# Moving the weight sums of the seven-product quads of the FFN to GpSimd

## The edit

The three additions of each of the six quads go from VectorE's program into GpSimd's, with the waits that belong to them; shape, operands and order of the additions stay the same. GpSimd's program interleaves them with its four transfers per step. VectorE's step keeps the remainders and the gating.

```diff
+SUM_UNIT = (1, 2, 3, 5, 6, 7)
...
-            for n in range(4 * (NF - 1)):
+            def add_down(n):
                 pool.wait_ge(down_out, n + 1)
                 pool.dma_start(proj[:, :, (n % 4) * NCOL:(n % 4 + 1) * NCOL], down[n % 2][:],
                                accum_op=ALU.add).then_inc(down_added[n % 2], 16)
+
+            def quad_sums(f, i):
+                u = SUM_UNIT[i]
+                r, t, n = f_raw[unit(f, u) % RAWS], sums[sum_buf(f, i)], sum_count(f, i)
+                if (f - 1) * NS + i >= SUMS:
+                    e, j = divmod((f - 1) * NS + i - SUMS, NS)
+                    pool.wait_ge(part_done, part(e + 1, SUM_PART[j]) + 1)
+                elif i == 0:
+                    pool.wait_ge(cmb_split, 4)
+                elif i == 2:
+                    pool.wait_ge(pair_used, G_F0 + 16)
+                pool.wait_ge(f_loaded[unit(f, u) % RAWS], 32 * (unit(f, u) // RAWS + 1))
+                nc.gpsimd.tensor_tensor(t[:, 0:2], r[:, 1:4:2], r[:, 0:1].to_broadcast([P, 2, NCOL]),
+                                        ALU.add).then_inc(sum_a, 1)
+                pool.wait_ge(sum_a, n)
+                nc.gpsimd.tensor_tensor(t[:, 2], t[:, 0], r[:, 3], ALU.add).then_inc(sum_b, 1)
+                pool.wait_ge(sum_b, n)
+                nc.gpsimd.tensor_tensor(t[:, 3], t[:, 2], r[:, 2], ALU.add).then_inc(sum_done, 1)
+
+            quad_sums(1, 0)
+            quad_sums(1, 1)
+            for f in range(1, NF):
+                for i in range(2, NS):
+                    quad_sums(f, i)
+                add_down(4 * f - 4)
+                if f < NF - 1:
+                    quad_sums(f + 1, 0)
+                add_down(4 * f - 3)
+                add_down(4 * f - 2)
+                if f < NF - 1:
+                    quad_sums(f + 1, 1)
+                add_down(4 * f - 1)
...
-            def sum_first(f, i, u):
...
-            def sum_rest(f, i, u):
...
             def feed_forward(f):
-                sum_first(f, 0, 1)
                 low_whole(f, N0, 0)
-                sum_rest(f, 0, 1)
-                sum_first(f, 1, 2)
                 low_three(f, S0W, 1, 0)
...
-                sum_first(f, 2, 3)
                 low_three(f, S1W, 2, 1)
                 low_sums(f, S1T, 1)
-                sum_rest(f, 2, 3)
                 low_three(f, S2W, 3, 2)
                 low_sums(f, S2T, 2)
-                sum_first(f, 3, 5)
                 low_whole(f, N1, 4)
-                sum_rest(f, 3, 5)
...
```

More of the change, by code:

```diff
@@ L254, in sum_buf, with sum_count @@
             return ((f - 1) * NS + i) % SUMS
+        def sum_count(f, i):
+            return (f - 1) * NS + i + 1
         def unit(f, u):
@@ L713, in high_sums @@
             def high_sums(f, p, i):
-                act.wait_ge(sum_done, (f - 1) * NS + i + 1)
+                act.wait_ge(sum_done, sum_count(f, i))
                 slot_free(f, p)
@@ L1160, in low_three @@
             def low_three(f, p, u, i):
-                v.wait_ge(sum_done, (f - 1) * NS + i + 1)
+                v.wait_ge(sum_done, sum_count(f, i))
                 v.wait_ge(part_hi, part(f, p) + 1)
@@ L1223, in feed_forward @@
                     low_acts(f, aT_lo, aT_hi, at[:, 0:2, :])
-                    sum_rest(f, 1, 2)
                 else:
                     low_sums(f, S0T, 0)
-                    sum_rest(f, 1, 2)
                     low_acts(f, aT_lo, aT_hi, at[:, 0:2, :])
-                sum_first(f, 2, 3)
                 low_three(f, S1W, 2, 1)
                 low_sums(f, S1T, 1)
-                sum_rest(f, 2, 3)
                 low_three(f, S2W, 3, 2)
                 low_sums(f, S2T, 2)
-                sum_first(f, 3, 5)
                 low_whole(f, N1, 4)
-                sum_rest(f, 3, 5)
-                sum_first(f, 4, 6)
                 low_three(f, S3W, 5, 3)
                 low_sums(f, S3T, 3)
-                sum_rest(f, 4, 6)
-                sum_first(f, 5, 7)
                 low_three(f, S4W, 6, 4)
                 low_sums(f, S4T, 4)
-                sum_rest(f, 5, 7)
                 low_three(f, S5W, 7, 5)
```

## The computation

```python
hf = _rms_norm(x, ffn_norm_g[l])
x = x + (jax.nn.silu(hf @ w_ffn_gate[l]) * (hf @ w_ffn_up[l])) @ w_ffn_down[l]
```

## The kernel as it stood

| | before |
|---|---|
| time, median | 1638.16 us |
| profiled execution: its time, its span | 1638.1 us, 1636.3 us |
| TensorE matmul busy | 1628.2 us (100%) |
| VectorE busy | 1183.0 us (72%) |
| ScalarE busy | 884.2 us (54%) |
| GpSimd busy | 79.7 us (5%) |
| chain that ended last, by engine | PE 97%, DVE 2% |

### One profiled run, no edit

The page is one execution under the profiler, slowest core; times in us unless marked ns, Lnnn a source line. Parts: engine busy times, 40 slices in busy tenths (PEclk is TensorE's granted clock), DMA queues, the critical chain, the costliest instruction groups (busy, mean ns, idle before and its releaser), DMA issues.

```text
span 1636.3 us, 20500 instructions
## 1 busy us (share of the span) xinstructions
PE 1628.2 (100%) x7412; PEld 1345.8 (82%) x7412; DVE 1183.0 (72%) x1201; ACT 884.2 (54%) x964; POOL 79.7 (5%) x73
## 2 busy tenths in 40 slices
PE   9999999999999999999999999999999999999999
PEld 7888888888888888888888887888888888888887
DVE  5565544554577767655565579999999999999995
ACT  6654544444555554444444564665665666656653
POOL 0000000000011100000000000100100100100101
PEclk9999999999999999999999999999999999999999
DMA  9876556566555555576655566868868868868866
GB/s 335 282 208 193 172 161 181 170 194 191 174 168 166 158 177 167 182 234 193 194 179 186 183 223 203 243 208 252 248 211 249 246 218 243 245 218 246 251 211 177
DMA packets 178002, 341.30 MB, mean 209 GB/s; under 512 B 11792, under 2 KB 16400, under 8 KB 177168
## 3 DMA queue, kind: packets, MB, share of 16 engines
q1 hardware_dynamic: 167056, 319.45, 60.4%
q0 software_dynamic: 10880, 20.97, 7.0%
HBM read 317.31 MB, written 2.10 MB: 195 GB/s over the span
## 4 chain that ended last, share of the span: by engine, by line
PE 97%; DVE 2%; DMA 0%; ACT 0%; issue 0%; SPq 0%; DVEq 0%
PE acc L1284 56%; PE at L1499 8%; PE at L1500 8%; PE at L1501 8%; PE acc L1500 4%; PE acc L1501 4%; PE acc L1499 4%; PE at L1306 2%; DVE sum_rest L1170 1%; PE at L1359 0%; PE at L1344 0%; DMA raw<-in_w_mem_kv 0%; DVE f_raw_rest L1164 0%; DVE sum L1184 0%; ACT f_hi L716 0%
## 5 line engine op out<-in xcount | busy, mean ns | idle before, releaser
L784 DVE TENSOR_TENSOR w_lo<-raw,w_hi 128x1024 fp32r<-128x1024 f32 x332 | 402.8, 1224 | 344.5 <-ACT w_hi L428 342.5
L428 ACT ACTIVATE w_hi<-raw 128x1024 fp32r<-128x1024 f32 x332 | 351.4, 1061 | 424.2 <-PE acc L1284 402.4
L1284 PE MATMUL acc<-w_hi,hT_hi 128*128 128x512 f32 x896 | 354.1, 395 | 0.1
L1284 PE MATMUL acc<-w_hi,hT_lo 128*128 128x512 f32 x896 | 349.1, 390 | 0.0
L1284 PE MATMUL acc<-w_lo,hT_hi 128*128 128x512 f32 x896 | 348.9, 389 | 0.0
L1284 PEld LDWEIGHTS acc<-w_hi,hT_hi 128*128 128x128 f32 x896 | 168.3, 188 | 36.4 <-issue 1.3
L1284 PEld LDWEIGHTS acc<-w_hi,hT_lo 128*128 128x128 f32 x896 | 168.2, 188 | 35.5
L1284 PEld LDWEIGHTS acc<-w_lo,hT_hi 128*128 128x128 f32 x896 | 168.4, 188 | 33.9
L716 ACT ACTIVATE f_hi<-sum 128x2048 fp32r<-128x2048 f32 x60 | 115.3, 1922 | 124.1 <-DVE sum L1191 124.1
L1284 PE MATMUL acc<-w_hi,oT_hi 128*128 128x512 f32 x448 | 176.1, 393 | 1.8 <-DVE oT_lo L803 1.3
L1284 PE MATMUL acc<-w_hi,oT_lo 128*128 128x512 f32 x448 | 174.5, 390 | 0.0
(11 more groups left out here) (215 smaller groups left out, 2207.1 us busy)
## 6 DMA issues: line engine op xcount, KB each, us to landing
raw<-in_w_in SPq DMA_DIRECT2D x208, 512.0 KB, 4.1
f_raw<-in_w_ffn_down SPq DMA_DIRECT2D x88, 512.0 KB, 4.7
f_raw<-in_w_ffn_gate SPq DMA_DIRECT2D x80, 512.0 KB, 4.0
f_raw<-in_w_ffn_up SPq DMA_DIRECT2D x80, 512.0 KB, 5.1
proj<-down POOLq DMA_DIRECT2D x40, 512.0 KB, 6.3
raw<-in_w_mem_kv SPq DMA_DIRECT2D x32, 512.0 KB, 6.5
raw<-in_w_out SPq DMA_DIRECT2D x32, 512.0 KB, 3.6
raw<-in_w_o_mem SPq DMA_DIRECT2D x16, 512.0 KB, 4.7
```

The lines of the kernel that those rows point to most:

```text
L428: act.activation(w_hi[:, s % RING], raw[:, s % RING], ACT.Copy).then_inc(hi_done, 1)
L784: v.tensor_tensor(w_lo[:, s % RING], raw[:, s % RING], w_hi[:, s % RING].bitcast(F32), ALU.subtract).then_inc(lo_done, 1)
L1284: e = pe.matmul(acc[p][:, t, :], a[:, k0 + k, tok], w[:, s % RING, k, :], start=first and k == 0 and n == 0, stop=last and k == 1 and n == 2)
```

## Measured

Slower: a run takes 6.3% more time than it did.

| | before | after |
|---|---|---|
| time, median | 1638.16 us | 1740.72 us (4 runs, 1739.78 to 1743.44) |
| profiled execution: its time, its span | 1638.1 us, 1636.3 us | 1741.21 us, 1739.0 us |
| VectorE busy, instructions | 1183.0 us, 1201 | 1228.7 us, 1021 |
| GpSimd busy | 79.7 us | 577.1 us |

The kernel after the change takes 1.0627 times as long as before, 95% interval 1.0609 to 1.0646: 102.6 us more.

What follows compares the result with a forecast made beforehand. TensorE was taken to bound the kernel, busy all 62.00 us of an FFN step; exclusion makes the step 70 us, and ten steps add about 80 us: 1720 us. Predicted 1715 us, range 1650 to 1775 us.

Steps and rivals of the forecast that it cites:

- engines which keep each other out make the step longer than TensorE's: FFN step: GpSimd additions and VectorE operations with two SBUF inputs exclude each other; step becomes 70 us, TensorE starves.
- taking the sums from VectorE could win nothing: FFN step: VectorE's sums are off the path; removing them wins at most a few microseconds of TensorE's idle time.
- GpSimd's price for a quad: Sums on GpSimd: assumed twice VectorE's time, 5.2 us per quad, 31 us per step.
- The budget of a step: FFN step: 39 us of VectorE's two-SBUF-input operations leave GpSimd 23 us of 62; with its 31 us, 70 us.
- waiting for buffers "may add some more": Three quads' sums, held by buffers, must fall between the seven-product parts; extra time possible, no size given.
- its own sum of 1720 us: Whole kernel: ten FFN steps of 70 us add about 80 us, giving 1720 us.
- The estimate of about 1685 us: Whole kernel, using 4497 ns per 2048-element GpSimd addition: step an estimated 66 to 67 us, kernel about 1685 us.
- The rival, two engines side by side at 1638 us: FFN step: no exclusion, sums stay ahead of TensorE in its 62 us, time 1638 us; within 0.2% given 0.18.

## Looking back

### Why the prediction was right, and where it was off

**The main cause.** An addition on GpSimd and a VectorE operation with two inputs in SBUF don't run at the same time: whichever comes second waits, inside its own instruction, for the whole of the first. The kernel went from 1638.2 us to 1740.7 us, VectorE's longest remainder from 2.29 to 3.52 us, and GpSimd's three additions from 5.0 us alone to 8.5 us per quad. With GpSimd's additions replaced by fills that only write, with all waits kept and 5.6 us per quad, the kernel took 1643.4 us. With VectorE's remainders replaced by fills and GpSimd's additions kept, it took 1636.6 us. Take away the reads of either side and all but some 5 us of the loss is gone; with both sides reading but nobody waiting for GpSimd's results, 83 of the 103 us stay (1721.2 us). The Trainium skill states it in SBUF — State Buffer, under who interferes with whom: a VectorE instruction with two SBUF inputs contends with a GpSimd instruction that reads SBUF, and not with one that only writes. Both runs with fills agree with that rule.

**That engines which keep each other out make the step longer than TensorE's** was the forecast, and it is what happened. The path in the kernel after runs through GpSimd: for 54.1 us of a step of 72.3 us it works through its six quads with hardly a gap, where they would take 30 us alone, and the chain of waits in that part is made of its additions and the three transfers that it issues between them. The other 18 us belong to TensorE at its full pace.

**That taking the sums from VectorE could win nothing** was right. TensorE was busy for all 62 us of a step before, and VectorE's 58.5 us stood in its shadow.

**GpSimd's price for a quad** was assumed at twice VectorE's, 5.2 us. It is 2.40 + 1.29 + 1.29 = 4.98 us alone, 1.92 times VectorE's 2.59 us. The Trainium skill's GPSIMD Engine Reference, section 3.1, has 4497 ns for one addition of 2048 elements, a ratio of 1.96. The ratio of 1.92 for the three shorter ones here agrees.

**The budget of a step** was mis-sized, though the total came out near. It set VectorE's operations with two SBUF inputs, 39 us, and GpSimd's 31 us against TensorE's 62 us, which makes a step of 70 us. Two things were wrong in it and offset each other. First, what a GpSimd addition takes from VectorE is less than its span: VectorE's 2.28 us operation becomes 3.37 us behind a short addition and its 1.76 us becomes 3.95 us behind a long one, so 1.09 us or 2.19 us per addition, 4.37 us per quad and 26.2 us per step. Second, that has to be added to all of VectorE's work, 43 us and not 39 us, since its operations run in order and one that waits holds up those behind it. The estimate from these is 43 + 26.2 = 69.2 us; in the run in which nobody waits for GpSimd the step was 70.6 us, with VectorE busy for 68.7 us of it. With only two quads on GpSimd the same sum gives 43 + 4 x 2.59 + 2 x 4.37 = 62.1 us, just at TensorE's 62.1 us before any wait; there VectorE was busy for 60.8 us, and the step was 64.2 us (1658.3 us), so the sum alone doesn't give the last 2 us.

**That waiting for buffers "may add some more"** left the wait for the sums without a price. In the kernel after VectorE waits for GpSimd before it may write the remainder over the quad, 69.8 us over the FFN. These are not simply added: while VectorE waits, GpSimd works unhindered, and VectorE is busy for 63.2 us of a step, where it was 68.7 us with nobody waiting. What is left between the two runs is about 2 us per step (1740.7 against 1721.2 us). That run also changed the buffers and waits of the other engines, so the 20 us are not split further. So the exclusion's share came out close, 83 us measured against 80 us, and the waits' 20 us were named and not priced. The forecast of 1715 us was 26 us too low; it stood even below its own sum of 1720 us.

**The estimate of about 1685 us,** worked out from the 4497 ns of the Trainium skill's GPSIMD Engine Reference, section 3.1, took only 39 us for VectorE as well, and so landed 56 us low. With 43 us the same figure gives an estimate of 43 + 27 = 70 us per step and 1718 us, close to the 1721.2 us with nobody waiting for the sums; the waits' 20 us come on top. It is the budget and not the page's figure that failed.

**The rival, two engines side by side at 1638 us,** is what the runs with one side's reads removed do. It was right about GpSimd's capacity: its 5.0 us per quad keep up with TensorE when nothing holds them up.

**The clock** moved a little and costs nothing that shows. Before, the granted clock is 1.00 in every step; after, it is 0.95 to 1.00 by step, falling in stretches in which TensorE starves (up to 3.4 us at a time). TensorE is busy for 66.9 us in a step at 0.95 and for 64.8 us in one at 1.00, with the work of 62.1 us, but both steps are 72.3 us long. 1.00 is the level of 2.4 GHz, and values below it are means that hold short times at the lower level, 1.2 GHz. In both runs with one side's reads removed it is back at 1.00.

### What to carry to other kernels

Before moving elementwise work from VectorE to GpSimd, ask whether GpSimd will read SBUF beside VectorE operations with two SBUF inputs. If so, little is offloaded: the sums of a quad were 2.59 us of VectorE's time, and on GpSimd they took up to 4.37 us from it. Budget it as VectorE's whole remaining program plus what GpSimd's additions take from it, and compare the sum with the pace of the limiting engine; in this kernel that sum went past TensorE's 62 us. What these runs show to be free of it is GpSimd work that only writes, and VectorE work with one input in PSUM. GpSimd operations that read one tile instead of two were not tried.

### What the runs showed of the hardware

VectorE operations with one input in PSUM are free of this. L1147, the remainder of the gated activations, reads PSUM and SBUF; its mean is 1225 ns before and after. In these rows of the kernel after, it runs at 1283.93 us while two GpSimd additions are open, and keeps its 1.23 us; the second addition keeps its 1.28 us. The VectorE operation before it, with two SBUF inputs, took 4.95 us in place of 2.29 us.

```profile
1278.58 4.95 DVE L1206 TENSOR_TENSOR sum_rest<-sum,f_hi 128x2048 fp32r<-128x2048 f32 x1 [0.20 <-ACT f_hi L752]
1281.45 3.24 POOL L437 TENSOR_TENSOR sum<-sum,f_raw 128x512 f32<-128x512 f32 x1
1283.93 1.23 DVE L1147 TENSOR_TENSOR aT_lo<-at,aT_hi 128x1024 fp32r<-128x1024 f32 x1 [0.40 <-ACT aT_hi L710]
1284.77 1.28 POOL L439 TENSOR_TENSOR sum<-sum,f_raw 128x512 f32<-128x512 f32 x1
```

When both have such work ready, the two engines alternate, one instruction each. In the kernel after, in the step from 1191 to 1263 us, each of the 12 lengthened VectorE operations holds the end of just one GpSimd addition, and ends 1.08 to 2.16 us after it, its own length less 0.1 to 0.2 us. GpSimd fills of 128x2048 took 1.81 us where no transfer was being issued before them, and left VectorE's two-input operations at their full speed (2284, 2292 and 1758 ns).
